# Neighbourhood and memory attention in pairs of items, with a second pair of score banks

**Profiler page.** How to read it: one execution, slowest core, us unless ns; L and a number is a source line. 1 busy time by engine, 2 the same in 40 slices (tenths; PEclk the granted TensorE clock), 3 DMA queues, 4 the chain that set the end, 5 groups by cost and what they waited for, 6 DMA issues and landing times.

```text
span 1007.2 us, 17828 instructions; the slowest of 8 cores (996.4 to 1007.2 us)
## 1 busy us (share of the span) xinstructions
PE 948.6 (94%) x6160; PEld 475.8 (47%) x6160; DVE 421.5 (42%) x635; ACT 486.5 (48%) x736; POOL 194.7 (19%) x190
## 2 busy tenths in 40 slices
PE   3896999989999999999999799899999999999996
PEld 2554546645556655544344333333444444444443
DVE  3523235645533564453434254554222222222376
ACT  5754664435566444566666466564222222222333
POOL 0010000000210000221112142334433343333200
PEclk9998999989999999999999999999999999999998
DMA  9981522323534145642333612325333051100295
GB/s 241 291 135 41 111 53 54 74 42 74 96 72 82 40 84 104 140 99 64 70 71 75 130 48 39 69 44 106 105 71 56 1 101 26 26 17 1 88 321 198
DMA packets 46807, 89.62 MB, mean 89 GB/s; under 512 B 16256, under 2 KB 25472, under 8 KB 46080
## 3 DMA queue, kind: packets, MB, share of 16 engines
q1 hardware_dynamic: 38368, 58.07, 20.9%
q0 software_dynamic: 8352, 30.41, 18.3%
HBM read 100.71 MB, written 8.55 MB: 108 GB/s over the span
## 4 chain that ended last, share of the span: by engine, by line
PE 84%; DMA 4%; ACT 3%; DVE 3%; issue 2%; SPq 2%; POOL 0%; DVEq 0%; ACTq 0%; POOLq 0%
PE psall L955 31%; PE psall L1049 16%; PE psall L933 9%; PE psall L1061 8%; PE psall L1075 5%; PE psall L982 4%; PE psall L1008 4%; PE psall L993 2%; PE psall L968 2%; DMA arena<-arena 2%; DMA accn<-x 1%; ACT za L1097 1%; ACT pt L1149 1%; PE psall L1017 1%; DMA scr_f<-cB 1%
## 5 line engine op out<-in xcount | busy, mean ns | idle before, releaser
L955 PE MATMUL psall<-hT,ring 128*128 128x512 bf16 x1536 | 362.8, 383 | 0.8 <-DVE hT L1227 0.8
L955 PEld LDWEIGHTS psall<-hT,ring 128*128 128x128 bf16 x1536 | 140.2, 98 | 175.2 <-issue 27.5
L1149 ACT ACTIVATE pt<-psall 128x1024 bf16<-128x1024 f32 (+3 forms) x176 | 167.6, 952 | 41.4 <-PE psall L968 24.6
L1049 PE MATMUL psall<-hT,ring 128*128 128x512 bf16 x768 | 181.4, 379 | 1.8 <-DVE arena L1240 1.8
L1178 ACT ACTIVATE arena<-psall,mb_sb 128x512 f32<-128x512 f32 x96 | 66.0, 687 | 178.7 <-PE psall L1049 178.6
L1299 DVE TENSOR_TENSOR arena<-psall,arena 128x512 f32<-128x512 f32 x96 | 66.4, 692 | 183.1 <-PE psall L1061 174.7
L933 PE MATMUL psall<-ring,hT 128*128 128x256 bf16 x1024 | 125.5, 278 | 5.5 <-DVE hT L1227 5.5
L1127 ACT ACTIVATE arena<-psall 128x512 bf16<-128x512 f32 x128 | 76.4, 597 | 109.2 <-PE psall L955 109.1
L1049 PEld LDWEIGHTS psall<-hT,ring 128*128 128x128 bf16 x768 | 75.0, 98 | 92.6 <-issue 2.5
L933 PEld LDWEIGHTS psall<-ring,hT 128*128 128x128 bf16 x1024 | 105.7, 115 | 21.0 <-issue 10.4
L1334 POOL DMA_DIRECT2D ring<-w_in x44 | 23.9, 545 | 357.4 <-PE psall L933 144.6
(11 more groups left out here) (90 smaller groups left out, 844.7 us busy)
## 6 DMA issues: line engine op xcount, KB each, us to landing
ring<-w_in POOLq DMA_DIRECT2D x44, 512.0 KB, 7.2
out<-hT SPq DMA_DIRECT2D x16, 512.0 KB, 4.3
arena<-arena SPq DMA_DIRECT2D x96, 64.0 KB, 2.6
accn<-x SPq DMA_DIRECT2D x8, 512.0 KB, 12.6
accd<-x SPq DMA_DIRECT2D x8, 512.0 KB, 14.1
accd<-scr_a SPq DMA_DIRECT2D x8, 512.0 KB, 6.1
arena<-scr_f SPq DMA_DIRECT2D x32, 128.0 KB, 4.2
arena<-scr_f SPq DMA_DIRECT2D x16, 256.0 KB, 3.3
```

Source lines behind the costliest of these rows:

```text
L955: m = e.matmul(o, lhsT=wv[:, c, col:col + 128], rhs=hT[:, c, j["tb"] * 512:(j["tb"] + 1) * 512], start=(c == 0), stop=(c == 7))
L1049: m = e.matmul(bank(b0), lhsT=wv[:, c, a["nc4"] % 2 * 128:a["nc4"] % 2 * 128 + 128], rhs=hT[:, c, sl], start=(c == 0), stop=(c == 7))
L1149: e.activation(out=ps[j["ip"]][:, :, lo:hi], in_=sv[:, :, lo:hi], func=AF.Exp, scale=sc_c if kind == "scoreC" else 0.125).then_inc(s_exp, 1)
```

**Timings so far.**

| what | value |
|---|---|
| median of 3 runs (lowest to highest) | 1005.34 us (1000.47 to 1009.62) |
| profiled execution, slowest core | 1008.25 us, span 1007.2 us |
| TensorE matmul busy | 948.6 us (94%) |
| ScalarE busy | 486.5 us (48%) |
| VectorE busy | 421.5 us (42%) |
| GpSimd busy | 194.7 us (19%) |
| share of TensorE in the chain that ended last | 84% |

**Task.**

```python
h = _rmsnorm(x, pre_norm)
parts = jnp.split(h @ w_in, split_at, axis=-1)
# A: dilated sliding-window attention, 3 groups of 8 heads      -> out_a
# B: neighbourhood attention, 8 heads of 64, 32 x 64 token grid, windows of 8 x 16
sc = einsum('bhrqd,bhrjkd->bhrqjk', q5, k_rows) * (hd ** -0.5)
p = softmax(where(col_mask, sc + bias, NEG), axis=(-2, -1))
out_b = einsum('bhrqjk,bhrjkd->bhrqd', p, v_rows)
# C: attention to 256 memory tokens, 4 heads of 128
out_c = softmax(q_c @ k_m.T * (128 ** -0.5)) @ v_m
gates = sigmoid(gate_logits + merge_bias)
y = (gates[0] * ((out_a * silu(g_a)) @ w_branch_a)
   + gates[1] * ((out_b * silu(g_b)) @ w_branch_b)
   + gates[2] * ((out_c * silu(g_c)) @ w_branch_c))
x = x + _rmsnorm(y @ w_out, post_norm)
```

**Modification.** In the stage of B and C the items go in pairs: the list has two sums of the pair before, two scores, one projection, two masks, and the second projection. The scores alternate between banks 2, 3 and banks 4, 5; so the projections and the sums of C have only banks 6 and 7 there. The finals have four pairs of tiles instead of three (4 KB of SBUF more per partition). A score waits for the exponential that last read its own banks. Counts of work are the same.

```diff
--- before.py
+++ after.py
@@ -27,12 +27,13 @@
 NXO = 6
 NON = 3
 NPB = 4
-NFIN = 3
+NFIN = 4
 NGT = 3
 NE = 23
 NP = 12
 SB, NB, DB = 2, 0, 1
 DENSE = (4, 5, 6, 7)
+DENSE2 = (6, 7)
 MPAIR = ((4, 5), (6, 7), (2, 3), (0, 1))
 
 
@@ -125,7 +126,10 @@
         self.n = {}
         self.bank_ring = 0
         self.held = set()
+        self.dense = DENSE
+        self.sbanks = (SB,)
         self.emptied = {b: (0, 0, 0, 0) for b in DENSE}
+        self.s_free = {}
         self.ring = {}
         self.waiting = []
 
@@ -176,7 +180,7 @@
 
     def bank(self, hold=False):
         while True:
-            b = DENSE[self.bank_ring % len(DENSE)]
+            b = self.dense[self.bank_ring % len(self.dense)]
             self.bank_ring += 1
             if b not in self.held:
                 break
@@ -260,7 +264,7 @@
     kmT = sb("kmT", [128, 4, 256], BF16)
     vm = sb("vm", [128, 2, 512], BF16)
     psall = nc.psum_tensor("psall", [128, 8 * 512], F32).__enter__()
-    arena = sb("arena", [128, 73216 // 2], BF16)
+    arena = sb("arena", [128, 77312 // 2], BF16)
 
     def at(off, size, dt):
         v = arena[:, off // 2:(off + size) // 2]
@@ -283,7 +287,7 @@
     rps = [at(o, 3072, F32) for o in (42752, 45824)]
     dS = [at(54784 + 4096 * i, 2048, F32) for i in range(NFIN)]
     tN = [at(56832 + 4096 * i, 2048, F32) for i in range(NFIN)]
-    gts = [at(67072 + 2048 * i, 2048, F32) for i in range(NGT)]
+    gts = [at(71168 + 2048 * i, 2048, F32) for i in range(NGT)]
 
     qcs = [memT[:, 2 * i:2 * i + 2, :].rearrange("p c n -> p (c n)") for i in range(4)]
     xss = [a_[:, i // 2, 1024 * (i % 2):1024 * (i % 2) + 1024] for a_ in (accn, accd) for i in range(4)]
@@ -580,8 +584,11 @@
 
     def step(**a_):
 
-        j = dict(n=P.count("sc"), ip=P.turn("p", NPB), **a_)
+        j = dict(n=P.count("sc"), ip=P.turn("p", NPB), sb=P.sbanks[P.turn("s", len(P.sbanks))], **a_)
         j["pfree"] = P.p_free[j["ip"]]
+        j["sfree"] = P.s_free.get(j["sb"], 0)
+        P.s_free[j["sb"]] = j["n"]
+        j["emptied"] = [P.emptied[b] for b in (j["sb"], j["sb"] + 1) if b in P.emptied]
         return j
 
     def att_items(w):
@@ -748,6 +755,8 @@
             for n in range(4):
                 dense.insert(2 * n + 6, lambda n=n: bias_piece(0, n))
         run_window(w, dense)
+    P.dense = DENSE2
+    P.sbanks = (SB, SB + 2)
 
 
     sc_c = float(128 ** -0.5)
@@ -843,17 +852,27 @@
             if pair < 3:
                 dense[2] = both(dense[2], lambda: bias_piece(pair + 1, b))
             done = 0
-            for n, item in enumerate(items):
-                drain_pv(1)
-                mask, pv = item()
-                pend_pv.append(pv)
-                if mask is not None:
-                    mask()
+            for n in range(0, len(items), 2):
+                drain_pv(0)
+                masks = []
+                for item in items[n:n + 2]:
+                    mask, pv = item()
+                    pend_pv.append(pv)
+                    masks.append(mask)
+                goal = (n + 2) * len(dense) // len(items)
+                dense[done]()
+                done += 1
+                for mask in masks:
+                    if mask is not None:
+                        mask()
                 P.tick()
-                goal = (n + 1) * len(dense) // len(items)
                 while done < goal:
+                    if done == goal - 1:
+                        P.tick()
                     dense[done]()
                     done += 1
+    for b in range(SB + 2, SB + 4):
+        P.emptied[b] = (0, 0, 0, 0, P.s_free[SB + 2])
 
     end = {k: P.now(k) for k in ("dg", "aev", "dev", "sc", "mask")}
     for nh in range(2):
@@ -895,7 +914,7 @@
             return ring[w["slot"]][:, :].rearrange("p (c n) -> p c n", c=nch)
 
         def bank_empty(counts):
-            for s_, n in zip((s_aev, s_dev, s_ae, s_de), counts):
+            for s_, n in zip((s_aev, s_dev, s_ae, s_de, s_exp), counts):
                 pe.wait_ge(s_, n)
 
         def tokens_ready(t0, n):
@@ -959,13 +978,15 @@
                 j = a["j"]
                 pe.wait_ge(s_hta, 9)
                 pe.wait_ge(s_htd, 9)
-                pe.wait_ge(s_exp, j["n"] - 1)
+                pe.wait_ge(s_exp, j["sfree"])
+                for counts in j["emptied"]:
+                    bank_empty(counts)
                 for which in range(2):
                     pe.wait_ge(s_back[which][j["w"] % (3 - which)], j["back"][which])
                 q_, k_ = qT[j["w"] % 3], kT[j["w"] % 2]
                 for (kt, q0, nq, scol) in j["mms"]:
                     for h in range(2):
-                        m = e.matmul(bank(SB + h)[:, scol:scol + nq], lhsT=k_[h * 64:(h + 1) * 64, kt * 128:kt * 128 + 128],
+                        m = e.matmul(bank(j["sb"] + h)[:, scol:scol + nq], lhsT=k_[h * 64:(h + 1) * 64, kt * 128:kt * 128 + 128],
                                      rhs=q_[h * 64:(h + 1) * 64, q0:q0 + nq], start=True, stop=True)
                 m.then_inc(s_sc, 1)
             elif kind == "pv":
@@ -984,13 +1005,15 @@
                 m.then_inc(s_pv, 1)
             elif kind == "scoreB":
                 j = a["j"]
-                pe.wait_ge(s_exp, j["n"] - 1)
+                pe.wait_ge(s_exp, j["sfree"])
+                for counts in j["emptied"]:
+                    bank_empty(counts)
                 pe.wait_ge(s_aev, j["need"])
                 q_, k_ = qT[j["w"] % 3], kT[j["w"] % 2]
                 for (t, u0, n, s0, off) in j["st"]:
                     q0 = 512 * j["b"] + 64 * u0
                     for h in range(2):
-                        m = e.matmul(bank(SB + h)[:, off:off + 64 * n],
+                        m = e.matmul(bank(j["sb"] + h)[:, off:off + 64 * n],
                                      lhsT=k_[h * 64:(h + 1) * 64, 128 * t:128 * t + 128],
                                      rhs=q_[h * 64:(h + 1) * 64, q0:q0 + 64 * n], start=True, stop=True)
                 m.then_inc(s_sc, 1)
@@ -1011,10 +1034,12 @@
                 m.then_inc(s_pv, 1)
             elif kind == "scoreC":
                 j = a["j"]
-                pe.wait_ge(s_exp, j["n"] - 1)
+                pe.wait_ge(s_exp, j["sfree"])
+                for counts in j["emptied"]:
+                    bank_empty(counts)
                 pe.wait_ge(s_aev, j["need"])
                 for mt in range(2):
-                    m = e.matmul(bank(SB + mt), lhsT=kmT[:, j["h"], mt * 128:(mt + 1) * 128], rhs=qcs[j["i"]],
+                    m = e.matmul(bank(j["sb"] + mt), lhsT=kmT[:, j["h"], mt * 128:(mt + 1) * 128], rhs=qcs[j["i"]],
                                  start=True, stop=True)
                 m.then_inc(s_sc, 1)
             elif kind == "pvC":
@@ -1144,7 +1169,7 @@
                 act.wait_ge(s_tr, 18)
                 act.wait_ge(s_sc, j["n"])
                 act.wait_ge(s_pv, j["pfree"])
-                sv = psall[:, SB * 512:(SB + 2) * 512].rearrange("p (h x) -> p h x", h=2)
+                sv = psall[:, j["sb"] * 512:(j["sb"] + 2) * 512].rearrange("p (h x) -> p h x", h=2)
                 lo, hi = (j["lo"], j["hi"]) if kind == "score" else (0, j["ncol"]) if kind == "scoreB" else (0, 512)
                 e.activation(out=ps[j["ip"]][:, :, lo:hi], in_=sv[:, :, lo:hi], func=AF.Exp,
                              scale=sc_c if kind == "scoreC" else 0.125).then_inc(s_exp, 1)
```

**Outcome.** The kernel now needs 1.9% more time.

The changed kernel took 1026.44 us (median) against 1007.48 us for the kernel before measured beside it; the ratio is 1.0188, 95% interval 1.015 to 1.0226. It is about 19 us slower, where +11 us had been forecast. Each median is of four executions, one of which was slow, with a lower granted clock on some of the cores; the ratio is of the other three.

A forecast was written before the change was run, and what follows sets the result against it. It took TensorE to bound the stage of branches B and C (about 272 us). Its terms, -8 - 5 + 13 + 11 + 6 - 6, gave +11 us, 1016 us, 8 times in 10 between 993 and 1030.

The forecast's parts named there:

- 6 us off, because the waits would overlap: Stage of B and C: some of TensorE's added waits (13, 11 and 6 us) overlap, so 6 us were taken off.
- The next projection waiting for the eviction of the sum of C, 6 us: After each sum of C, the next projection waits for that sum's eviction on VectorE: 0.4 us x 15 = 6 us added.
- 5 us gained from scores not waiting for exponentials: Scores' 9.4 us wait for exponentials mostly goes with the second score banks and fourth finals tile; 5 us counted as saved.
- Fewer changes of matmul shape, 8 us saved: On TensorE, 16 shape changes per six-item block become 10, about 0.08 us each, in 16 blocks: 8 us saved.
- Sums waiting for masks behind a gate product, 13 us: Where a pair's first projection is a gate, masks end late on VectorE; first sum waits 0.7 to 1 us per block.
- The sum of C waiting for a bank, 11 us: Sum of C needs both remaining banks, one just filled by a projection: 0.4 us in 8 blocks, 1 us in 8.

**Why the prediction had the direction right and the size too small.**

The forecast was 1016 us, 11 us more than before; measured was 19 us more (1026.44 against 1007.48 us, ratio 1.0188). The main cause of the slowdown: with the second pair of score banks only two banks were left to the projections and the sum of C, and in the list the first projection stood ahead of the masks, so TensorE waited for evictions and masks in every block. The trace after shows 35.4 us of such waits in the stage. The order of the masks was worth 11 us: with the masks listed first the ratio was 1.0076. With the sum of C in other banks as well it was 1.0013. With the banks and finals tiles of the change but the items one at a time, as before, it was 1.0194.

The forecast named these waits. The step that failed is the 6 us it took off because the waits would overlap: they do not.

Point by point:

- **6 us off, because the waits would overlap.** This is the step that failed most. The three waits, forecast at 30 us and cut to 24, show 33.0 us of idle in the trace. They lie at three different places of a block and nothing hides them: the stage was 13.7 us shorter with the masks moved, 5.8 us shorter with the sum of C in other banks, and 19.1 us shorter with both.
- **The next projection waiting for the eviction of the sum of C, 6 us.** Too small: 8.3 us shown as idle for that eviction, and 0.60 us per ordinary block by starts where 0.4 was put. The eviction takes 0.69 us, but more than that lies between the sum and the next matmul into one of its banks. The sum's last two matmuls (from 530.33 us, 0.215 each) were fed in by 530.76; the next matmul there started at 532.01, 1.25 us later: 0.41 until VectorE starts, 0.69, and 0.15 back.
- **5 us gained from scores not waiting for exponentials.** Too small for the changed kernel, and the cause is open. All 9.4 us of these waits are gone from its trace, and the block with the longest, 5.0 us, became 4.7 us shorter while the others became longer. Which part of the change does this is not shown. The fourth finals tile alone does not: with it as the only change the time stayed (1.0007, 0.9981 to 1.0034), the long wait of a score went, and a sum waited 4.3 us instead, for denominators that came back late through DRAM.
- **Fewer changes of matmul shape, 8 us saved.** Right, a little low. An ordinary block took 16.39 us before; with the masks first and the sum of C in other banks it takes 16.77 us, of which 1.05 are a wait, so the six changes that are gone save 0.67 us, and about 11 us in 16 blocks. The Trainium skill, TensorEngine Tiling (Array Packing), section Key Properties, says that a change of tiling mode drains TensorE; the trace fits that: matmul pairs of one mode start 0.24 us apart, 0.32 us where the mode changes.
- **Sums waiting for masks behind a gate product, 13 us.** Right: 13.9 us are shown as idle, and moving the masks ahead gave 11 us back. The mechanism was the queue order on VectorE, not late exponentials: masks that come first are done while the gate's projection still runs.
- **The sum of C waiting for a bank, 11 us.** Right: 10.8 us shown.

Without the 6 us for overlap the forecast's own terms give -8 - 5 + 13 + 11 + 6 = +17 us, near the 19 measured. That they come so near is in part luck. The waits were larger than their terms, 35.4 us against 30, with 2.4 us of projections waiting for a gate product that the forecast did not have; the two savings were larger too, about 11 and 9.4 us against 8 and 5. The places of the waits were read rightly; the 6 us were taken from no row.

**What to carry to other kernels.**

Count PSUM banks by their turnaround, not by the duration of the eviction: here 1.25 us went by for an eviction of 0.69 us, and with two banks for two users TensorE waited wherever one user followed the other. In a kernel with one list for all engines, look at each engine's own order: an operation that waits for a later result (a gate product) should not stand ahead of one whose input is ready (a mask). A deeper ring for late data can move the wait to the next instruction that needs such data: with a fourth finals tile alone a sum waited 4.3 us where a score had waited 5.0, and the time stayed. And do not let waits of one engine cancel in a forecast unless a row shows that one hides the other.

**What was not expected of the hardware.**

TensorE's granted clock fell behind idle time. In the kernel before, TensorE stood idle for 5.04 us until 568.59 us; rows by stretch (us, then busy us of each engine; the column of the clock is the third from the end):

```profile
568.60:569.20 0.60, 0.60 (x3) 0.16 (x4) 0.60 (x2) 0.33 (x1) 0.00 (x0) 0.50 1.13 165
...
570.00:571.00 1.00, 1.00 (x4) 0.41 (x3) 0.58 (x1) 0.32 (x1) 0.91 (x1) 0.50 1.04 209
...
572.00:573.00 1.00, 1.00 (x10) 0.35 (x10) 0.02 (x1) 0.72 (x2) 0.00 (x0) 1.00 0.08 4
```

The granted clock was 0.50 (the 1.2 GHz level) behind the idle time and 1.00 again at 572 us; one projection took 2.92 us from start to start instead of 1.83, so the wait cost about 1 us more than its idle time. In the changed kernel the clock stayed at 1.00 from 515 to 552 us, through waits of 0.50 to 0.63 us each. But it fell there too: two sums waited 0.86 and 1.05 us for masks (until 576.95 and 578.62 us), and from 580 to 582 us the granted clock was 0.50.

A mask on VectorE takes longer beside a GpSimd product. With four finals tiles alone:

```profile
556.63 0.69 DVE L1278 TENSOR_TENSOR pt<-pt,arena 128x1024 bf16<-128x1024 bf16 x1 [0.83 <-ACT pt L1149]
...
558.53 1.26 POOL L1355 TENSOR_TENSOR accd<-arena 128x512 bf16<-128x512 f32 x1 [8.74 <-DMA arena<-scr_f]
559.12 1.22 DVE L1278 TENSOR_TENSOR pt<-pt,arena 128x1024 bf16<-128x1024 bf16 x1 [0.56 <-ACT pt L1149]
```

The same mask took 0.69 us by itself and 1.22 us when it started inside the product; it ended 0.55 us after the product did (559.79). In the trace of the kernel before, on all cores, each of the 69 masks of 1024 elements a partition that started inside such a product with more than 0.3 us of it to go ended 0.55 us after it. The Trainium skill, SBUF — State Buffer, section SBUF: two separate sides, says that the two engines share a port pair as an exclusive lock, held for the whole instruction; the trace agrees with it, since none of these masks ended before its product. No run here puts a price on it for the whole kernel.
